# Stick-breaking mixers: keys and second half of the queries projected with the weight blocks stationary

### Which function is being tuned?

```python
def stick_breaking_mixer(xn, w_qkv, w_o):            # xn: 256 x 1024, normalized rows
    qkv = (xn @ w_qkv).reshape(b, s, 3, 16, 64)      # 16 heads of width 64
    q, k, v = ...
    z = einsum('bhqd,bhkd->bhqk', q, k) * 64 ** -0.5
    mask = key_pos < q_pos
    log_beta = log_sigmoid(z)
    log_1m_beta = where(mask, log_sigmoid(-z), 0)
    suffix = cumsum(log_1m_beta, reverse=True) - log_1m_beta
    weights = where(mask, exp(log_beta + suffix), 0)
    return einsum('bhqk,bhkd->bhqd', weights, v) @ w_o
```

### What was edited?

Jobs 2, 3 and 4 of both mixers (the keys, and the second half of the queries) are projected in the second form, by a new `turned_job`: for each of the job's two parts, four units with the weight blocks 0 and 1 (u = 0, banks 4 and 5), then four with the blocks 2 and 3 (u = 1, banks 0 and 1). The results are tiles b = 2 to 7 and need no transposes, so `sb_turn` stays for b = 0 and 1 only. Places (j, t, k) of `sb_between` mean in a turned job: t the part, k from 0 to 3 the units of u = 0, from 4 to 7 those of u = 1.

Each of the six tiles leaves PSUM in three steps: ACT copies the lower half (`sb_lower`), DVE adds the upper half (`sb_sum`), which frees the two banks, and POOL multiplies with the row of scales. That row is made by `rows_of_scales` ahead of job 2 and copied twice by ACT (once times 0.125, for the queries). Six results and their `evac` (72 rows of line 856 were all of the kernel's; 12 go) and six of eight `sb_copy` of each mixer go. A turned job waits for the sums of the job before it, u by u; job 5 waits for the sum of tile 6, the first values wait for tile 7; the scores wait for the tiles' scaling. The core of it (counters, semaphores and the move of `rows_of_scales` out of `ffn` are left out):

```diff
@@ -541,6 +546,15 @@
             first = 2048 * (b // 2 % 2) + 1024 * (b // 4) + 512 * (b % 2)
             return arena[:, first:first + 512]

+        def split_banks(b, lower):
+
+            first = 4 if b % 2 == 0 else 0
+            return ps[:, first:first + 2, SEQ * lower:SEQ * (lower + 1)]
+
+        def tile_rows(b):
+
+            return turned_tiles(b).rearrange("p (m n) -> p m n", m=2)
+
         def swish_half(t, half):

             return (proj[:, t, half * BANK:(half + 1) * BANK],
...
@@ -1102,31 +1116,36 @@
                 nc.scalar.activation(xhi[:, 2 * b:2 * b + 2, :], ps[:, mixed_bank(b), :].rearrange("p (k n) -> p k n", k=2),
                                      ACT.Copy).then_inc(xhi_ready, 1)

+            def sb_lower(s, b):
+                act.wait_ge(job_done, s["n_job"] - 12 + nth_job(b // 2 + 1, b % 2))
+                nc.scalar.activation(tile_rows(b), split_banks(b, 1), ACT.Copy).then_inc(lower_ready, 1)
+
             def sb_lin(s, part0, evac):

+                act.wait_ge(row_ps, s["n_rows"])
+                nc.scalar.activation(ROW, ps[:, 3, 0:SEQ], ACT.Copy)
+                nc.scalar.activation(ROW_Q, ps[:, 3, 0:SEQ], ACT.Copy, scale=0.125).then_inc(row_ready, 1)
+                hi_to(part0 + 8, 2)
+                sb_copy(s, 0)
                 hi_to(part0 + 9)
-                evac(2, 0)
+                sb_lower(s, 2)
                 hi_to(part0 + 10)
-                sb_copy(s, 0)
-                evac(2, 1)
-                sb_copy(s, 2)
-                hi_to(part0 + 11)
-                evac(3, 0)
+                sb_lower(s, 3)
+                hi_to(part0 + 11, 2)
+                sb_lower(s, 4)
                 hi_to(part0 + 12)
-                evac(3, 1)
-                hi_to(part0 + 13)
-                sb_copy(s, 4)
+                sb_lower(s, 5)
                 sb_exp(s, 0)
                 sb_log(s, 0)
-                evac(4, 0)
-                hi_to(part0 + 14)
+                hi_to(part0 + 13)
+                sb_lower(s, 6)
                 sb_exp(s, 1)
                 sb_log(s, 1)
-                evac(4, 1)
+                sb_lower(s, 7)
+                hi_to(part0 + 14)
                 sb_exp(s, 2)
                 sb_log(s, 2)
                 hi_to(part0 + 15)
-                sb_copy(s, 6)
                 sb_weights(s, 0)
                 sb_weights(s, 1)
                 for p in (3, 4):
...
@@ -1822,17 +1841,30 @@
                 dve.wait_ge(sum_done, 8 * s["n_sb"] + p + 1)
                 nc.vector.tensor_tensor(SZ[p % 4], SZ[p % 4], sums(p), ALU.subtract).then_inc(arg_ready, 1)

+            def sb_sum(s, b):
+                dve.wait_ge(lower_ready, 6 * s["n_sb"] + b - 1)
+                nc.vector.tensor_tensor(tile_rows(b), split_banks(b, 0), tile_rows(b), ALU.add).then_inc(tile_summed, 1)
+
             def sb_lin(s, part0):

+                lo_to(part0 + 8, 2)
+                sb_copy(s, 1)
+                lo_to(part0 + 9)
+                sb_sum(s, 2)
                 lo_to(part0 + 10)
-                sb_copy(s, 1)
-                lo_to(part0 + 11)
+                sb_sum(s, 3)
+                lo_to(part0 + 11, 2)
                 sb_masked(s, 0)
                 sb_negated(s, 0)
-                sb_copy(s, 3)
+                sb_sum(s, 4)
+                lo_to(part0 + 12)
+                sb_sum(s, 5)
                 lo_to(part0 + 13)
                 sb_masked(s, 1)
                 sb_negated(s, 1)
+                sb_sum(s, 6)
+                lo_to(part0 + 13, 2)
+                sb_sum(s, 7)
                 lo_to(part0 + 14)

             def mix_sb(s, part0):
...
@@ -2129,6 +2159,12 @@

             def mix_sb(s):
                 p0 = 8 * s["n_sb"]
+                pool.wait_ge(row_ready, s["n_rows"])
+                for b in range(2, 8):
+                    pool.wait_ge(tile_summed, 6 * s["n_sb"] + b - 1)
+                    row = ROW_Q if b in (4, 5) else ROW
+                    nc.gpsimd.tensor_tensor(tile_rows(b), tile_rows(b), row.unsqueeze(1).to_broadcast([P, 2, SEQ]), ALU.mult
+                                            ).then_inc(tile_scaled, 1)
                 for p in range(8):
                     pool.wait_ge(n_ready, p0 + p + 1)
                     if p >= 2:
...
@@ -2433,10 +2469,42 @@
                 def parts_of(j):
                     return [part0 + 2 * j, part0 + 2 * j + 1]

+                def turned_job(j):
+
+                    for jj, n in enumerate(parts_of(j)):
+                        for u in range(2):
+                            if jj == 0 and j > 2:
+                                pe.wait_ge(tile_summed, 6 * s["n_sb"] + 2 * (j - 3) + u + 1)
+                            elif jj == 0 and u == 0:
+                                pe.wait_ge(lin_evac, base + 1)
+                            for kk in range(PANELS):
+                                k = PANELS * jj + kk
+                                between(mix, j, jj, PANELS * u + kk)
+                                if u == 0:
+                                    weights(n, kk)
+                                for m in range(2):
+                                    at = kk * BANK + (2 * u + m) * P
+                                    nc.tensor.matmul(ps[:, (4, 0)[u] + m, :], whi[n % HIS][:, at:at + P],
+                                                     xs[:, k, :, :].rearrange("p h n -> p (h n)"), start=(k == 0), stop=False)
+                                for m in range(2):
+                                    at = kk * BANK + (2 * u + m) * P
+                                    ins = nc.tensor.matmul(ps[:, (4, 0)[u] + m, 0:SEQ], wlo[n % LOS][:, at:at + P],
+                                                           xhi[:, k, :], start=False, stop=(k == KT - 1))
+                            if jj == 1:
+                                ins.then_inc(job_done, 1)
+                            elif u == 1:
+                                ins.then_inc(w_used, 1)
+
                 first_jobs(s, lin_bank, parts_of)
-                for j in range(2, jobs):
+                if s["woven_kind"] == "mix_sb":
+                    rows_of_scales(s)
+                    for j in (2, 3, 4):
+                        turned_job(j)
+                for j in range(5 if s["woven_kind"] == "mix_sb" else 2, jobs):
                     for t in range(NT):
-                        if tight and j > 2:
+                        if s["woven_kind"] == "mix_sb":
+                            pe.wait_ge(tile_summed, 6 * s["n_sb"] + 5)
+                        elif tight and j > 2:
                             pe.wait_ge(lin_evac if t == NT - 1 else lin_first, base + j)
                         else:
                             pe.wait_ge(lin_evac, base + j - 1)
...
@@ -2678,25 +2746,23 @@

             def sb_turn(s, b):

-                base = s["n_lin"] - 6
-                pe.wait_ge(lin_evac, base + (2, 3, 4, 5)[b // 2])
-                if b >= 2 and b % 2 == 0:
-                    pe.wait_ge(qk_act, s["n_qka"] + b // 2)
-                elif b >= 2:
-                    pe.wait_ge(qk_dve, s["n_qkd"] + b // 2)
+                pe.wait_ge(lin_evac, s["n_lin"] - 3 + 2)
+                if b == 1:
+                    pe.wait_ge(row_ready, s["n_rows"])
                 for i in range(2):
-                    c = (512, 1024, 1536, 2048)[b // 2] + 256 * (b % 2) + P * i
+                    c = 512 + 256 * b + P * i
                     for t in range(NT):
-                        ins = nc.tensor.transpose(ps[:, b % 2, i * 256 + t * P:i * 256 + (t + 1) * P], proj[:, t, c:c + P], ident)
+                        ins = nc.tensor.transpose(ps[:, 2 + b, i * 256 + t * P:i * 256 + (t + 1) * P], proj[:, t, c:c + P], ident)
                 ins.then_inc(qk_tr, 1)

             def sb_scores(s, p):

                 p0 = 8 * s["n_sb"]
-                if p // 2 % 2 == 0:
-                    pe.wait_ge(qk_act, s["n_qka"] + 2 + p // 4 * 2)
-                else:
-                    pe.wait_ge(qk_dve, s["n_qkd"] + 2 + p // 4 * 2)
+                if p < 2:
+                    pe.wait_ge(qk_act, s["n_qka"] + 1)
+                elif p < 4:
+                    pe.wait_ge(qk_dve, s["n_qkd"] + 1)
+                pe.wait_ge(tile_scaled, 6 * s["n_sb"] + (p // 2 + 1 if p < 4 else p // 2 + 3))
                 if p >= 1:
                     pe.wait_ge(zc_ready, p0 + p)
                 q, k = tile_of(p), tile_of(8 + p)
...
@@ -2736,25 +2802,17 @@
             def sb_between(s, j, t, k):

                 at = (j, t, k)
-                if at == (2, 1, 5):
+                if at == (2, 0, 6):
                     sb_turn(s, 0)
                     sb_turn(s, 1)
-                elif at == (3, 0, 2):
-                    sb_turn(s, 2)
                 elif at == (3, 1, 2):
                     sb_scores(s, 0)
-                elif at == (4, 0, 2):
-                    sb_turn(s, 3)
-                    sb_turn(s, 4)
                 elif at == (4, 1, 4):
```

(56 more changed lines are left out.)

### What did one profiled run look like?

One profiled execution on the slowest core, in us unless ns is written; L12 is line 12 of the kernel. 1 busy time (PEld: TensorE's weight loads), 2 busy tenths in 40 slices (PEclk: granted clock), 3 DMA queues, 4 the chain that ended last, 5 costly groups with the idle time before them and its releaser, 6 DMA issues. The chain is left out here.

```text
span 1725.0 us, 22550 instructions
## 1 busy us (share of the span) xinstructions
PE 1716.4 (100%) x8566; PEld 1423.9 (83%) x8566; DVE 1184.6 (69%) x1678; ACT 1040.2 (60%) x1657; POOL 145.3 (8%) x121
## 2 busy tenths in 40 slices
PE   9999999999999999999999999999999999999998
PEld 7888887788888877888888888888888888788887
DVE  7766567667666778766667766588776666786664
ACT  7665567657555766654475644477665446665542
POOL 0000011200000010211000111002011100102110
PEclk9999999999999999999999999999999999999999
DMA  9544453255454533555444555454455544335551
GB/s 366 202 188 178 172 203 141 95 196 211 180 195 165 213 122 123 207 194 186 182 188 167 214 190 194 171 207 147 158 208 189 186 183 187 130 116 220 186 193 72
DMA packets 45995, 311.60 MB, mean 181 GB/s; under 512 B 5472, under 2 KB 5856, under 8 KB 9664
## 3 DMA queue, kind: packets, MB, share of 16 engines
q1 hardware_dynamic: 45328, 309.00, 48.8%
q0 software_dynamic: 272, 1.05, 0.2%
q10 hardware_dynamic: 288, 0.11, 0.0%
HBM read 309.09 MB, written 1.05 MB: 180 GB/s over the span
## 5 line engine op out<-in xcount | busy, mean ns | idle before, releaser
L1338 DVE SCALAR_TENSOR_TENSOR wlo<-raw,first,whi 128x512 fp32r<-128x512 f32 x704 | 503.0, 775 | 125.3 <-ACT whi L721 124.6
L721 ACT ACTIVATE whi<-raw,first 128x512 fp32r<-128x512 f32 x704 | 451.4, 714 | 109.7 <-PE ps L2193 81.0
L2191 PE MATMUL ps<-whi,xs 128*128 128x512 f32 (+1 forms) x1184 | 472.4, 399 | 1.3 <-DVE wlo L1338 1.2
L2193 PE MATMUL ps<-whi,xs 128*128 128x512 f32 (+1 forms) x1184 | 460.9, 389 | 0.0
L2192 PE MATMUL ps<-wlo,xs 128*128 128x512 f32 (+1 forms) x1184 | 460.0, 388 | 0.0
L1335 DVE TENSOR_TENSOR wlo<-raw,whi 128x2048 fp32r<-128x2048 f32 x110 | 251.5, 2307 | 67.9 <-ACT whi L712 67.8
L2191 PE MATMUL ps<-whi,hhi 128*128 128x512 f32 x720 | 281.8, 391 | 0.0
L2193 PE MATMUL ps<-whi,hlo 128*128 128x512 f32 x720 | 280.3, 389 | 0.0
L2192 PE MATMUL ps<-wlo,hhi 128*128 128x512 f32 x720 | 280.3, 389 | 0.0
L2191 PEld LDWEIGHTS ps<-whi,xs 128*128 128x128 f32 x1184 | 222.4, 188 | 48.3 <-issue 4.2
L2193 PEld LDWEIGHTS ps<-whi,xs 128*128 128x128 f32 x1184 | 222.2, 188 | 46.9
(11 more groups left out here) (239 smaller groups left out, 1308.5 us busy)
## 6 DMA issues: line engine op xcount, KB each, us to landing
raw<-in_w_parts SPq DMA_DIRECT2D x283, 1024.0 KB, 4.8
gain<-in_gains SPq DMA_DIRECT2D x10, 512.0 KB, 6.4
raw<-in_w_parts SPq DMA_DIRECT2D x5, 512.0 KB, 8.7
x<-in_x SPq DMA_DIRECT2D x2, 512.0 KB, 10.1
arena<-in_bias_line POOLq DMA_DIRECT2D x1, 1024.0 KB, 12.4
out<-x SPq DMA_DIRECT2D x4, 256.0 KB, 2.0
proj<-in_x_turned SPq DMA_DIRECT2D x2, 256.0 KB, 4.4
raw<-in_w_parts SPq DMA_DIRECT2D x2, 256.0 KB, 4.4
```

Of the source, the lines that this page charges most:

```text
L721: nc.scalar.activation(whi[n % HIS][:, cols], raw[n % LOS][:, cols], ACT.Copy, scale=gcol[:, COLUMNS[n] + kk:COLUMNS[n] + kk + 1]).then_in ...
L1338: nc.vector.scalar_tensor_tensor(out=lo[:, cols], in0=whole[:, cols], scalar=gcol[:, COLUMNS[n] + kk:COLUMNS[n] + kk + 1], in1=hi[:, cols] ...
L2191: nc.tensor.matmul(out_ap, a_hi, wh, start=first, stop=False)
L2193: return nc.tensor.matmul(out_ap, a_lo, wh, start=False, stop=last)
```

### How fast was the old version?

| | |
|---|---|
| median of 3 runs | 1726.62 us (1726.4 to 1727.19) |
| the profiled execution | 1727.09 us |
| its span, first to last instruction | 1725.0 us |
| PE busy | 1716.4 us |
| DVE busy | 1184.6 us |
| ACT busy | 1040.2 us |
| POOL busy | 145.3 us |

### What did the forecast say?

PE was taken to bound the kernel, busy 1716.4 of 1725.0 us. Per mixer -1.6 + 0.4 + 5.0 + 1.9 = +5.7, two mixers +11.4 on 1726.62, gave 1738.0 us, bounds 1735.6 to 1739.0.

### Did it help?

Change in run time: +0.64%.

The changed kernel takes **1738.0 us** (median of 6 runs, 1737.1 to 1738.61), the kernel before 1726.9 beside it (6 runs, 1726.4 to 1727.52). The ratio is 1.0064, 95% interval 1.0054 to 1.0074: slower by 11.1 us (9.3 to 12.8). The profiled execution took 1738.06, its span is 1736.3 us, 11.3 more than before.

A forecast was written before the change was run, and what follows sets the result against it.

The forecast's parts named there:

- PE's own work: Per mixer: transposes removed -2.68, slower turned units +0.9, transposes for the row of scales +0.22; sum -1.6 us.
- low end: Tile 3 at 0, second wait at 1.4, and 0.3 more saved before job 4: +4.5 us per mixer, 1735.6.
- group 7: A single group of four transposes behind the first sums that PE no longer does; a single group takes 0.45 us.
- Tile 3: Job 3: PE waits for DVE's sum of tile 3, delayed by POOL's product of tile 2; 0 to 0.8, taken 0.4 us.
- The scores of pair 3: Early in job 5, PE waits 5.0 us for pair 2's mask, behind a chain starting at job 4's end.
- The second wait: Ahead of the first sums, PE waits for DVE: at least 1.4, taken 1.9 us with POOL's product delaying the softplus.
- Rival 3: PE's clock falls to half in the 5 us wait: +2.2 to +7.2 us for both mixers, about 1742; chance 0.20.
- rival 1: Mask of pair 2 and sums are ready in time, so only PE's saving remains: 1723.4 us; chance 0.06.
- Rival 2: The first wait takes up the second, PE finds the sums ready: +3.8 us per mixer, 1734.2; chance 0.12.
- The sum: Per mixer -1.6 + 0.4 + 5.0 + 1.9 = +5.7 us; two mixers +11.4, forecast 1738.0 us.

The follow-up runs named there:

- r2_tile3: The change with part 13 split earlier on ACT and DVE, tile 7's sum and product later, tile 3's sum between part 9's second and third panels; 1723.6 us.
- e1_part13_early: The change with ACT's split of part 13 moved ahead of pair 1's exponent, nothing else moved; 1729.55 us.
- d1_filler: The change with 20 unused matmuls of 512 columns on PE ahead of the scores of pair 3; 1737.87 us.
- p1_no_scaling: The change with POOL's products cut from 256 tokens to the first 8, the other scaling left out; 1737.43 us.

### Why was the prediction right, step by step?

- **PE's own work, -1.6 per mixer: right, and a little more.** r2_tile3 is 3.3 us faster than before (1.7 to 4.8 by its interval); two times 1.6 is 3.2. But 0.24 of waiting is still in each of its mixers: from the first sums of the first mixer (628.50) to those of the last (1485.72) it takes 857.22, 1.61 less than before, so PE's own work is some 1.85 less. That is inside the 0.3 that the prediction's low end allowed. In the changed kernel the gain behind the last first sums is 0.39 (group 7, forecast 0.45). From the first mixer's sums to pair 2 of the last it is 0.84, so 0.45 for job 2 to job 4 when group 7 is taken off, where the forecast's terms give 0.3 (four groups 1.78, less 0.9, 0.22 and 0.4 at tile 3).
- **Tile 3, 0.4: right.** From 1465.36 it takes 1.10 where a unit takes 0.70. Panels beside POOL's product took 3.78, 1.04 more than without, inside the 0 to 1.5 that were allowed. Tiles 4, 5 and 6, costed at nothing, show no hole.
- **The scores of pair 3, 5.0: right, link by link.** Predicted at 0.20, 0.70, 2.62, 4.85, 5.45, 6.4 and 6.5 behind job 4's end; measured 0.20, 0.70, 2.63, 4.84, 5.44, 6.39 and 6.54. e1_part13_early takes the wait for job 4 out of it, and 4.0 of the 5.0 are gone.
- **The second wait, 1.9: right as a price, wrong in form.** The prediction looked for a gap ahead of the first sums. The trace has none: PE was slow there instead of idle. With the clock held up (d1_filler) the gap is there. PE's own 3.0 are 3.03 from start to start and the wait is 1.73, of which 0.43 is POOL's product holding up the softplus. Forecast for the two together 4.9; 4.76 at full clock, 5.30 and 4.75 in the changed kernel.
- **Rival 3, the clock: it did fall, and cost 0.5 us where 2.2 to 7.2 were named.** The step that was off is that half speed would double all of PE's work up to the sums, or to the second ones. In the last mixer it set in late, in the first it ended ahead of the sums, and a matmul at half clock took 0.43, not twice 0.227; so PE's 3.03 became 5.30 in the first mixer and no more than 4.75 in the last, not 6.0. Of the 2.27 lost in the first, 1.73 lay inside the wait for DVE. This cover is the reason that the prediction gave against the rival, but its price had taken it off already (6.0 against 4.9); what made the price too high is the shorter slow stretch.
- **Rivals 1 and 2 fell.** The cover did not hold, but the 1723.4 that rival 1 priced is what the better order comes to (1723.6). Rival 2 needed some 3.0 from scores to sums; with the clock held up, where nothing but the wait for DVE slows PE, it was 4.76.
- **The sum.** Forecast +5.7 per mixer and +11.4 us in all; measured +5.49 from first sums to first sums, +11.3 in the span and 11.1 in the medians. That the total agrees to 0.1 to 0.3 is partly luck: the second wait was set 0.2 too high and PE's saving some 0.25 too low in each mixer, and the first mixer's 0.54 of clock came on top.

The Trainium skill says in "SBUF — State Buffer", section "SBUF: two separate sides", that a DVE operation with two inputs in SBUF and GpSimd exclude each other. The runs agree in kind: panels and softplus, two inputs in SBUF, lose 1.04 and 0.43 beside a product, and of the panels at 1461.46 it is one that is held up (1.79, the others 0.74 to 0.75); the mask, with one input in PSUM, ran beside the product at 1494.28 in the 0.95 of the earlier trace rows. The 1.04 is somewhat less than the 1.27 that a whole product takes with DVE idle (1487.08). The runs also show that the loss need not reach the end: the softplus's 0.43 was worth 0.43 per mixer at full clock, and without it PE at half clock gained nothing.

### What carries over to other kernels?

When a step leaves PSUM by a new way, write down for each engine's queue which of its instructions can start only after which end of work on PE, and look for one that stands ahead of something PE needs sooner; here a copy that waits for job 4 stood ahead of a split that did not need it, and that wait alone cost 8 of 11 us. Sums of busy time said that ACT and DVE had room, which was true and of no use. And a wait behind a longer wait may not show as one: compare start to start, since an engine at half clock looks busy.

### What did the runs show that was not expected?

- A PE gap of 5.0 us brought the granted clock from 1.00 to 0.50 in both mixers, but not at the same point: in the first it read 0.50 while PE was still idle, in the last 1.00 up to the moment PE resumed. In p1_no_scaling it was down before PE resumed in both. What sets the point was not tried and stays open.
- POOL's product of 128 x 512 takes 1.27 at 1494.28, beside the mask and the softplus, as much as at 1487.08 with DVE idle, and 1.68 at 1461.68, beside DVE's panels, which take 1.04 longer for four: there both lose.
